# Two feed-forward groups multiplied from the un-normalised sum, with the layer norm entered at eviction

### What is the reference?

```python
def layer_norm(x, g, b):
    xf = x.astype(jnp.float32)
    mu = jnp.mean(xf, axis=-1, keepdims=True)
    var = jnp.mean(jnp.square(xf - mu), axis=-1, keepdims=True)
    return ((xf - mu) * lax.rsqrt(var + LN_EPS) * g.astype(jnp.float32) + b.astype(jnp.float32)).astype(x.dtype)

def merge_and_ffn(x, oa, ob, ga, gb, w_oa, w_ob, w_out, ln1_g, ln1_b, w_ffn_in, w_ffn_out, ln2_g, ln2_b):
    ...
    mix = (jax.nn.sigmoid(ga) * pa + jax.nn.sigmoid(gb) * pb) @ w_out
    h = layer_norm(ALPHA * x + mix, ln1_g, ln1_b)
    gate, up = jnp.split(h @ w_ffn_in, 2, axis=-1)
    f = (jax.nn.silu(gate) * up) @ w_ffn_out
    return layer_norm(ALPHA * h + f, ln2_g, ln2_b)
```

### What was edited?

Groups 0 and 1 of the first feed-forward half are made from UH and UL, the two parts of U times g, without mean, deviation and bias. Two further columns carry -g and b, so the same products yield, for each output channel, minus W times g and W times b. The eviction then forms (product + mean * column T) * reciprocal deviation + column T+1 before the sigmoid and the multiplications. UH (ScalarE) and UL (VectorE) are made beside the output projection's evictions. The statistics are summed by TensorE behind chunk 0 of group 0; variance, centring, scaling and splitting for the later groups are put between the weight splits of groups 0 and 1. Group 0 writes banks 4 to 7 and group 1 banks 0 to 3. WARM_UP and its products are gone; the loops of the output projection on ScalarE and VectorE are unrolled. Left out of the diff below are the new semaphores, the range of the remaining loops on VectorE and ScalarE and the removed calls of the old norm.

```diff
--- before.py
+++ after.py
@@ -44,7 +44,7 @@
 C_QA, C_KVA, C_QB, C_GATE = 0, 1024, 1280, 5888
 CK = 1024
 RING = 4
-WARM_UP = 13
+FOLDED = 2
 AHEAD = 3
 NKEY_B = 3 * P + 3 * NS
 NKEY_A = P + NS
@@ -287,6 +287,9 @@
         RS = at("RS", [P, T], R1 + 21888)
         VAR = at("VAR", [P, T], R1 + 23040)
         SQ = at("SQ", [P, 4, T], R1 + 24192)
+        Z = at("Z", [P, 4, T], R1 + 24192)
+        UH = at("UH", [P, KT, T + 2], R2 + 2304, F32R)
+        UL = [at("UL0", [P, KT // 2, T + 2], R1 + 28800, F32R), at("UL1", [P, KT // 2, T + 2], R2 + 27648, F32R)]
         X1H = at("X1H", [P, KT, T], 49152, F32R)
         X1L = at("X1L", [P, KT, T], 67584, F32R)
         HH = at("HH", [P, FT_HALF, T], R2, F32R)
@@ -320,6 +323,7 @@
         SNM = at("SNM", [P, 6], R6 + 1760)
         SLS = at("SLS", [P, 6], R6 + 1792)
         SES = at("SES", [P, 6], R6 + 1824)
+        CW = at("CW", [P, 4, 2], R6 + 1632)
         SRL = at("SRL", [P, 6], R6 + 1856)
         WARM = at("WARM", [P, 1], R6 + 1888)
         lnrow = at("lnrow", [64, P], R6 + 1920)
...
@@ -921,31 +927,50 @@
 
                 for m in range(4):
                     u_made(act, which, n0 + m)
-                    nc.scalar.activation(SQ[:, m, :], U[:, bass.ds(n0 + m, 1), :].rearrange("p n t -> p (n t)"), ACT.Square)\
-                        .then_inc(sq_done, 1)
+                    nc.scalar.activation(SQ[:, m, :], U[:, n0 + m, :], ACT.Square).then_inc(sq_done, 1)
+                    if which == 0:
+                        nc.scalar.activation(UH[:, n0 + m, 0:T], U[:, n0 + m, :], ACT.Copy, scale=LNP[:, 0, n0 + m:n0 + m + 1])\
+                            .then_inc(uh_done, 1)
 
             def outp(i):
                 copy_b3(8 + i)
                 for k in range(8):
                     split(PH_OUT, i, k)
+                if i == 0:
+                    act.wait_ge(ml_done, KT)
+                    act.wait_ge(chunk_used, PH_OUT.chunk0)
+                    nc.scalar.activation(UH[:, :, T], LNP[:, 0, :], ACT.Copy, scale=-1.0).then_inc(gw_hi, 1)
+                    nc.scalar.activation(UH[:, :, T + 1], LNP[:, 1, :], ACT.Copy).then_inc(gw_hi, 1)
                 squares(0, 4 * i)
-            loop(act, PH_OUT, outp)
-
-            def norm(which):
-
-                nc.scalar.activation(WARM[:, :], ones[:, 0:1], ACT.Sqrt)
-                act.wait_ge(sum_pe, 2 * which + 1)
-                nc.scalar.activation(RS[:, :], bank[4][:, 0:T], ACT.Square).then_inc(mu_done, 1)
-                nc.scalar.activation(MU[:, :], bank[4][:, 0:T], ACT.Copy).then_inc(mu_done, 1)
-                act.wait_ge(var_done, 2 * which + 1)
-                nc.scalar.activation(VAR[:, :], VAR[:, :], ACT.Sqrt).then_inc(sd_done, 1)
-                for k in range(KT):
-                    act.wait_ge(nrm_done, KT * which + k + 1)
-                    nc.scalar.activation(X1H[:, k, :], U[:, k, :], ACT.Identity, bias=LNP[:, 1, k:k + 1])\
-                        .then_inc(x1h_done, 1)
-                    if k in (7, 11, 15):
-                        for c in (k - 7) // 2, (k - 7) // 2 + 1:
-                            split(PH_F1[0], 0, c)
+            for i in range(4):
+                outp(i)
+
+            def folded(i):
+
+                def high(n):
+                    for k in range(4 * n, 4 * n + 4):
+                        act.wait_ge(nrm_done, k + 1)
+                        nc.scalar.activation(X1H[:, k, :], U[:, k, :], ACT.Identity, bias=LNP[:, 1, k:k + 1])\
+                            .then_inc(x1h_done, 1)
+
+                copy_b3(12 + i)
+                for k in range(8):
+                    split(PH_F1[0], i, k)
+                    if (i, k) == (0, 1):
+                        nc.scalar.activation(WARM[:, :], ones[:, 0:1], ACT.Sqrt)
+                        act.wait_ge(sum_pe, 1)
+                        nc.scalar.activation(RS[:, :], bank[0][:, 0:T], ACT.Square).then_inc(mu_done, 1)
+                        nc.scalar.activation(MU[:, :], bank[0][:, 0:T], ACT.Copy).then_inc(mu_done, 1)
+                        act.wait_ge(var_done, 1)
+                        nc.scalar.activation(VAR[:, :], VAR[:, :], ACT.Sqrt).then_inc(sd_done, 1)
+                    elif (i, k) in ((0, 3), (0, 6), (1, 2), (1, 5)):
+                        high(2 * i + (k > 3 - i))
+                for j in range(2):
+                    act.wait_ge(z_done, 4 * i + j + 1)
+                    nc.scalar.activation(SG[:, j, :], Z[:, j, :], ACT.Sigmoid, bias=CW[:, j, 1:2]).then_inc(sg_done, 1)
+                for j in range(2):
+                    act.wait_ge(tile_free, PH_F1[0].tile0 - FREE0 + 4 * i + 2 + j + 1)
+                    nc.scalar.activation(HH[:, 2 * i + j, :], HF[:, j, :], ACT.Copy).then_inc(hh_done, 1)
 
             def gained(n, dst):
 
...
@@ -1000,8 +1024,9 @@
                         nc.scalar.activation(HH[:, bass.ds(2 * i + j, 1), :].rearrange("p n t -> p (n t)"), HF[:, j, :],
                                              ACT.Copy).then_inc(hh_done, 1)
                 if half == 0:
-                    ffn_in(0)
-                    with act.Fori(1, 11) as i:
+                    for i in range(FOLDED):
+                        folded(i)
+                    with act.Fori(FOLDED, 11) as i:
                         ffn_in(i)
                 else:
                     with act.Fori(0, 8) as i:
@@ -1370,10 +1395,31 @@
 
             nc.vector.memset(SUMS[:, :, :], 0.0).then_inc(sum_done, 1)
 
+            def gain_low():
+
+                dve.wait_ge(gw_hi, 2)
+                for h in range(2):
+                    v = slice(8 * h, 8 * h + 8)
+                    nc.vector.scalar_tensor_tensor(out=UL[h][:, :, T], in0=LNP[:, 0, v], scalar=-1.0, in1=UH[:, v, T].bitcast(F32),
+                                                   op0=ALU.mult, op1=ALU.subtract).then_inc(gw_low, 1)
+                    nc.vector.tensor_tensor(UL[h][:, :, T + 1], LNP[:, 1, v], UH[:, v, T + 1].bitcast(F32), ALU.subtract)\
+                        .then_inc(gw_low, 1)
+
+            def gained_low(n):
+
+                dve.wait_ge(uh_done, n + 1)
+                nc.vector.scalar_tensor_tensor(out=UL[n // 8][:, n % 8, 0:T], in0=U[:, n, :], scalar=LNP[:, 0, n:n + 1],
+                                               in1=UH[:, n, 0:T].bitcast(F32), op0=ALU.mult, op1=ALU.subtract)\
+                    .then_inc(ul_done, 1)
+
             def outp(i):
                 for k in range(8):
-                    if not (k == 7 and isinstance(i, int)):
+                    if not (k == 7 and i == 3):
                         split(PH_OUT, i, k)
+                    if i and k < 4:
+                        if i == 1 and k == 0:
+                            gain_low()
+                        gained_low(4 * i - 4 + k)
                     m = k // 2
                     n = 4 * i + m
                     if k % 2 == 0:
@@ -1390,25 +1436,27 @@
                     nc.vector.tensor_tensor(one(U, n), bank[m][:, 0:T], one(U, n), ALU.add).then_inc(tile_free, 1)
                     if m:
                         sums(0, n - 1, m - 1)
-                if not isinstance(i, int):
+                if i < 3:
                     sums(0, 4 * i + 3, 3)
-            with dve.Fori(0, 3) as i:
+            for i in range(4):
                 outp(i)
-            outp(3)
             split(PH_OUT, 3, 7)
-
-            def norm(which):
-                v = [U[:, 4 * n:4 * n + 4, :] for n in range(4)]
+            for n in range(12, KT):
+                gained_low(n)
+
+            def folded(i, banks):
+                ph = PH_F1[0]
+                t0 = ph.tile0 + 4 * i
 
                 def centre(n):
-                    nc.vector.tensor_tensor(v[n], v[n], MU[:, :].unsqueeze(1).broadcast_to([P, 4, T]), ALU.subtract)\
-                        .then_inc(cen_done, 1)
+                    v = U[:, 4 * n:4 * n + 4, :]
+                    nc.vector.tensor_tensor(v, v, MU[:, :].unsqueeze(1).broadcast_to([P, 4, T]), ALU.subtract).then_inc(cen_done, 1)
 
                 def scale(n):
 
-                    dve.wait_ge(cen_done, 4 * which + n + 1)
+                    dve.wait_ge(cen_done, n + 1)
                     for k in range(4 * n, 4 * n + 4):
-                        nc.vector.scalar_tensor_tensor(out=U[:, k, :], in0=U[:, k, :], scalar=LNP[:, 2 * which, k:k + 1],
+                        nc.vector.scalar_tensor_tensor(out=U[:, k, :], in0=U[:, k, :], scalar=LNP[:, 0, k:k + 1],
                                                        in1=RS[:, :], op0=ALU.mult, op1=ALU.mult).then_inc(nrm_done, 1)
 
                 def low(n):
@@ -1419,25 +1467,57 @@
                                                        in1=X1H[:, k, :].bitcast(F32), op0=ALU.add, op1=ALU.subtract)\
                             .then_inc(x1l_done, 1)
 
-
-                dve.wait_ge(mu_done, 2 * which + 1)
-                dve.wait_ge(sum_pe, 2 * which + 2)
-                link(nc.vector.tensor_tensor(VAR[:, :], bank[5][:, 0:T], RS[:, :], ALU.subtract))
```

(136 more changed lines are left out.)

### Where does the old version spend its time?

The page is one execution under the profiler, slowest core; times in us unless marked ns, Lnnn a source line. Parts: engine busy times, 40 slices in busy tenths (PEclk is TensorE's granted clock), DMA queues, the critical chain, the costliest instruction groups (busy, mean ns, idle before and its releaser), DMA issues.

```text
span 1681.5 us, 31773 instructions
## 1 busy us (share of the span) xinstructions
PE 1653.2 (98%) x12443; PEld 1608.1 (96%) x12443; DVE 973.5 (58%) x1333; ACT 700.1 (42%) x1048; POOL 128.6 (8%) x225
## 2 busy tenths in 40 slices
PE   8999999799999999999999999999999999999998
PEld 7999999778799999999899999999999999999998
DVE  4457777565489986756954444444444444444553
ACT  4344444256653333333543333344333334343443
POOL 1012223431201100000000000000000000000000
PEclk9999999899999999999999999999999999999999
DMA  6589999878378877687497888877787887657663
GB/s 213 167 277 319 315 344 316 286 223 259 116 255 276 282 246 243 217 257 255 139 313 242 273 256 251 273 248 257 248 295 246 254 266 251 198 165 244 195 195 102
DMA packets 204402, 410.89 MB, mean 244 GB/s; under 512 B 12396, under 2 KB 105958, under 8 KB 200064
## 3 DMA queue, kind: packets, MB, share of 16 engines
q1 hardware_dynamic: 177728, 254.41, 47.1%
q10 hardware_dynamic: 7488, 91.33, 16.4%
q0 software_dynamic: 19104, 64.00, 11.7%
HBM read 403.50 MB, written 94.92 MB: 296 GB/s over the span
## 4 chain that ended last, share of the span: by engine, by line
PE 87%; DMA 6%; DVE 3%; issue 1%; ACT 1%; POOL 1%; DVEq 0%; SPq 0%; ACTq 0%
PE bank L1513 85%; DMA tok_scratch<-TOKS 3%; DMA QST<-tok_scratch 2%; PE bank L1516 2%; DMA raw<-in_w_in_dram 1%; DVE PROD L1081 1%; DVE wlo L1056 1%; DMA xs_s<-in_x_sample_dram 0%; POOL KST L532 0%; DVE ST L1085 0%; ACT whi L687 0%; POOL out_dram L523 0%; POOL QST L534 0%; DVE SP L1149 0%; DVE RS L1430 0%
## 5 line engine op out<-in xcount | busy, mean ns | idle before, releaser
L1056 DVE TENSOR_TENSOR wlo<-raw,whi 128x1024 fp32r<-128x1024 f32 x473 | 576.6, 1224 | 602.2 <-ACT whi L687 601.7
L687 ACT ACTIVATE whi<-raw 128x1024 fp32r<-128x1024 f32 x473 | 499.8, 1060 | 796.4 <-PE bank L1513 636.9
L1513 PE MATMUL bank<-X1H,whi 128*128 128x288 f32 x1408 | 416.9, 296 | 1.8 <-DVE X1L L1418 1.6
L1513 PE MATMUL bank<-X1L,whi 128*128 128x288 f32 x1408 | 415.4, 295 | 0.0
L1513 PE MATMUL bank<-X1H,wlo 128*128 128x288 f32 x1408 | 414.0, 294 | 0.0
L1513 PE MATMUL bank<-XH,whi 128*128 128x288 f32 x1248 | 379.2, 304 | 0.0
L1513 PE MATMUL bank<-XL,whi 128*128 128x288 f32 x1248 | 369.7, 296 | 0.0
L1513 PE MATMUL bank<-XH,wlo 128*128 128x288 f32 x1248 | 368.3, 295 | 0.0
L1513 PEld LDWEIGHTS bank<-X1H,whi 128*128 128x128 f32 x1408 | 263.7, 187 | 2.5 <-issue 2.0
L1513 PEld LDWEIGHTS bank<-X1H,wlo 128*128 128x128 f32 x1408 | 265.2, 188 | 0.0
L1513 PEld LDWEIGHTS bank<-X1L,whi 128*128 128x128 f32 x1408 | 264.2, 188 | 0.0
(11 more groups left out here) (291 smaller groups left out, 1519.5 us busy)
## 6 DMA issues: line engine op xcount, KB each, us to landing
raw<-in_w_ffn_in_dram SPq DMA_DIRECT2D x176, 512.0 KB, 4.7
raw<-in_w_in_dram SPq DMA_DIRECT2D x156, 512.0 KB, 5.7
out_dram<-in_cache_b_dram ACTq DMA_DIRECT2D x28, 2336.0 KB, 10.9
raw<-in_w_ffn_out_dram SPq DMA_DIRECT2D x88, 512.0 KB, 4.8
KST<-in_cache_b_dram POOLq DMA_DIRECT2D x32, 512.0 KB, 5.3
QST<-tok_scratch POOLq DMA_DIRECT2D x32, 512.0 KB, 7.0
VST<-in_cache_b_dram POOLq DMA_DIRECT2D x16, 1024.0 KB, 7.8
raw<-in_w_out_dram SPq DMA_DIRECT2D x32, 512.0 KB, 5.0
```

Source lines behind the costliest of these rows:

```text
L687: nc.scalar.activation(whi[s][:, :], raw[s][:, :], ACT.Copy).then_inc(hi_done, 1)
L1056: nc.vector.tensor_tensor(wlo[s][:, :], raw[s][:, :], whi[s][:, :].bitcast(F32), ALU.subtract).then_inc(lo_done, 1)
L1513: return nc.tensor.matmul(out, lhsT, rhs, start=start, stop=stop, **kw)
```

### How long did it take before?

| | before |
|---|---|
| time, median of 3 | 1681.92 us (1681.88 to 1683.23) |
| profiled execution: time, span | 1683.34 us, 1681.5 us |
| TensorE busy | 1653.2 us (98%) |
| VectorE busy | 973.5 us (58%) |
| ScalarE busy | 700.1 us (42%) |
| granted TensorE clock, mean | 0.996 |
| chain that ended last | PE 87%, DMA 6%, DVE 3%, ACT 1% |

### Faster or slower?

About level: a run takes 0.16% more time than it did.

The changed kernel took 1684.43 us (median of 12, 1683.22 to 1685.99), the kernel before 1681.6 us (12, 1679.72 to 1685.25). The ratio is 1.0016, 95% interval 1.0009 to 1.0024: slower by 2.7 us, inside the range that was given and on the side that was not forecast.

The account below looks back on a forecast made before the run. VectorE was taken to bound the third group's start: from 810.8 us, 53.4 us of operations and some 6 of waits give about 870, against 871.3 before; net about 1 us gained, 1680.8 us, 8 in 10 between 1676.5 and 1685.

Parts of the forecast that it names:

- the range that was given: Whole kernel: 8 times in 10 between 1676.5 and 1685 us.
- the side that was not forecast: Whole kernel: 1680.8 us predicted, about 1 us gained; chances 0.3 faster, 0.56 within 0.2%, 0.14 slower.
- TensorE's 11 us hole at the norm: Between output projection and first feed-forward group: TensorE dry from 808.9 to 819.93 us, only sums and filler products.
- That VectorE takes the gain back: Before the third group: VectorE takes back most of the some 9 us by which it could start earlier.
- The sizes of VectorE's own work: VectorE from 810.8 us to the third group: splits, low parts, norm, variance and evictions, 53.4 us in all.
- The waits between: Same VectorE chain: some 6 us of waiting for ScalarE's high parts between its operations.
- later than forecast (64.6 us against 61.1): Third group's start: predicted at about 870 us, with TensorE dry at the output projection's end at 808.9.
- its case for a slower kernel: Splits queued behind norm and eviction refill the weight ring late, transfers land late; third group 4 us later, 1686 us.
- The start before: Third group in the kernel before the change: said to begin near 871.3 us, with the HT operation.
- mere fillers of the hole: Old norm, TensorE: the 11 us hole is filled only by sums and filler products.
- two stalls of TensorE, 2 and 6 us: TensorE stalls some 2 us in the second group, for a split behind the eviction, and 6 before the third.

### Why was the prediction wrong?

**The main cause.** The change makes the first two feed-forward groups from the un-normalised sum, and that does remove TensorE's 11 us hole at the norm. But the third group cannot start before VectorE and ScalarE have worked off, each in its program order, the weight splits, the norm and the longer eviction, and in this chain they now also wait for weights that land late behind two cache copies. It took 64.6 us from the end of the output projection to the third group, against 63.2 us before. Without the late weights it took 60.4 us, 2.8 us less than before; the late weights cost 4.2 us. TensorE, started 11 us earlier, stood still twice on the way (3.9 and 4.3 us), its clock fell to 0.50 in both stalls, and the third group, begun at half clock, lost 1.3 us. -2.8 + 4.2 + 1.3 = 2.7 us, the measured loss (ratio 1.0016, 1.0009 to 1.0024).

**That VectorE takes the gain back: right.** The claim was that not TensorE but VectorE's queue sets the third group's start. With centring, scaling and splitting done for 8 of 288 tokens, the start came 8.0 us earlier and the kernel was 5.9 us faster than before. With only the mean and deviation at eviction thinned to 8 tokens it came 3.2 us earlier. The Trainium skill (PSUM — Partial Sum Buffer, section "Engine vs sequencer instructions") calls the queues of ScalarE and VectorE strict FIFO. The trace agrees: the split that TensorE needed at 844 us stood behind the whole eviction and ended at 848.1.

**The sizes of VectorE's own work: near, and too high in the sum.** Variance, root and reciprocal were put at 3.6 us and took 3.3 with a wait of 0.6 in them (813.74 to 817.06); the eviction was put at 7.5 and took 6.7 with a wait of 0.3 in it; the first part of the next was put at 1.2 and took 1.1. All operations were put at 53.4 us; the chain from 808.62 to 871.06 less its waits leaves 50.6.

**The waits between: wrong, and the step that failed.** The sum allowed 6 us in which VectorE waits for ScalarE; the trace has 11.8 us. Of the 5.8 us too few, the operations put 2.8 us too high hide about half, so the third group came 3.5 us later than forecast (64.6 us against 61.1). The late transfers make up 4.2 of the 5.8 us. The prediction named late transfers only in its case for a slower kernel, and there as the result of a weight ring refilled late; here they come from two cache copies, 2336 KB each. Where VectorE had room to spare, weights landed as late before the change as after it (up to 15.1 us, now up to 11.1) and TensorE waited for none of them. The change takes this room away. It also moves the first copy: issued 28.7 us after the output projection before, it is now issued 1.3 us after it, and the weight transfer behind it took 11.1 us where the median is 3.8. The second stays where it was (38.9 us, now 38.5). VectorE, with nothing else it may do, waited 2.65 us for ScalarE behind the first and 1.2 us behind the second. With both copies issued in two groups of the second feed-forward half that have none, no transfer took over 5.0 us, VectorE's waits for ScalarE fell to 7.6 us, and the third group started 60.4 us after the output projection. No run moves one copy alone. That the forecast of 61.1 us comes near these 60.4 is in part luck: the waits that remain are still 1.6 us above the 6, and the operations 2.8 us below their 53.4.

**The start before: misread.** The prediction took 871.3 us, the time of an eviction on VectorE, for the start of the third group before the change. It began at 872.03. By the prediction's own sum the gain would have been about 2 us and not 1, so this does not explain the miss.

**The clock: left out.** The prediction called the 13 products behind the old norm's sums mere fillers of the hole. With them the clock was 1.00 from 808 to 821 us, the whole hole (busy time by stretch: PE, PEld, DVE, ACT, POOL, clock, DMA share, GB/s):

```profile
808.00:821.00 13.00, 10.26 (x47) 7.89 (x46) 12.38 (x22) 5.68 (x12) 0.00 (x0) 1.00 0.20 63
```

The change drops them, and the prediction forecast two stalls of TensorE, 2 and 6 us, without asking what the clock would do in them. With fillers put into both stalls the clock stayed at 1.00, the third group started at the same 64.6 us and the rest of the span was 1.3 us shorter; the kernel measured 1.0007 (0.9998 to 1.0016). The other slow stretch, 5.4 us of products in the second group, cost nothing, since TensorE only reached its next wait later. That it was these 13 products that held the clock in the old hole is argued from this; no run takes them out of the kernel before.

**Both together.** With the copies moved and fillers before the third group the ratio was 0.9993 (0.9984 to 1.0002), by the profile 2.8 us better than before, by the timed runs 1.2. Moved copies alone gave 1.0003 (0.9994 to 1.0012). The profiles thus account for the two terms as 4.2 and 1.3 to 1.6 us. Of the timed runs only those with both mended lie clear of the changed kernel's interval, by about 4 us; each alone is in the right direction and overlaps it.

**What stays open.** The time ahead of the change differs by up to 3.1 us from profile to profile (start of the folded groups at 806.7 to 809.8 us); that may be why the timed gains of the last two kernels are smaller than the profiled ones, and no run tested it. Even with both mended the profile shows no more than 2.8 us of gain, as the chain of VectorE and ScalarE, without late transfers, still lets the third group start only that much earlier than before.

### What carries over to other kernels?

When work is moved off the engine that sets the time, follow the queue of the engine that receives it up to the next point where the first one needs something from it, and count its waits as well as its operations: here an 11 us hole came back as a chain 1.4 us longer than the old one. A wait that cost nothing before is not free after the change if the room that hid it is what the change uses up. Look at every transfer whose place in program order moves with the change, and at those that were late already; here a large copy issued ahead of a ring of small loads delayed the one load that was needed, and moved to a crowded place it cost even more (1.0036 in the second feed-forward product). And where the last stall before a long dense stretch can't be avoided, keep TensorE busy through it; here only that stall's clock counted, 1.3 to 1.6 us of it.

### What did the runs show of the hardware?

TensorE stopped at 844.3 us; the clock was still 1.00 in the stretch 845 to 846, fell to 0.50 before 847, and came back near 853.6, 5.4 us after products had resumed. After the second stall it came back 3 us after products had resumed. A stall of 1.0 us (the first one of the kernel with the copies moved to the second half) left it at 1.00, and so did one of 2.8 us (the only one of the kernel with the thin norm). At half clock the products of 290 columns started 0.242 us apart, at full clock 0.135 us. The Trainium skill (TensorE: Matmul & The Clock Gate, section "Wait — 56ns, not 53.3ns?") puts the distance of products at the lower level at columns divided by 1.2 GHz, by estimate 242 ns here, with which the trace agrees, and at the upper level at columns divided by 2.4 GHz plus 2.5 ns, by estimate 123 ns. The trace differs: 135 ns were measured here, where each product has a weight load of its own, and the measurement decides.
